# Every third residual tile of layer 1's feed-forward weights, subtracted by GpSimd instead of VectorE

### Which function is being tuned?

```python
h = jnp.square(jax.nn.relu(x @ mlp_w1[layer]))
x = layer_norm(DEEPNORM_ALPHA * x + h @ mlp_w2[layer], ln_ffn_g[layer], ln_ffn_b[layer])
```

### What does the change do?

Of the parts 2 to 63, those whose number is a multiple of three (3, 6, ..., 63, which makes 21) are given to GpSimd; VectorE keeps 43. The operation is the same subtraction on the same tiles. The one semaphore of the rests becomes two, one for each engine; TensorE waits on that of the part's maker, and the load of a slab waits on both.

```diff
+    on_pool = [J for J in range(2, PARTS) if J % 3 == 0]
+    on_dve = [J for J in range(PARTS) if J not in on_pool]
...
-            eng.wait_ge(s_wl, 4 * (n - FIRST) + 4)
+            J = 4 * (n - FIRST) + 4
+            eng.wait_ge(s_lp, sum(j < J for j in on_pool))
+            eng.wait_ge(s_ld, sum(j < J for j in on_dve))
...
+                for J in on_pool:
+                    pool.wait_ge(s_wh, J + 1)
+                    pool.tensor_tensor(wl(J), weights(J), wh(J).bitcast(F32), ALU.subtract).then_inc(s_lp, 1)
...
+                def wait_low(J):
+                    if J in on_pool:
+                        pe.wait_ge(s_lp, on_pool.index(J) + 1)
+                    else:
+                        pe.wait_ge(s_ld, on_dve.index(J) + 1)
...
-                        pe.wait_ge(s_wl, J + 1)
+                        wait_low(J)
...
                 for J in range(2, PARTS):
-                    low(J)
+                    if J in on_dve:
+                        low(J)
```

More of the change, by code:

```diff
@@ L2666, in phase_layer1 @@
         s_wh = sem("wh_done")
-        s_wl = sem("wl_done")
+        s_lp = sem("low_by_pool")
+        s_ld = sem("low_by_dve")
         s_part = sem("part_used")
@@ L2875, in second @@
                         for q in range(4):
-                            pe.wait_ge(s_wl, part("w2", s, q) + 1)
+                            wait_low(part("w2", s, q))
                     pe.wait_ge(s_hl, s + 1)
@@ L3043, in low @@
                     dve.wait_ge(s_wh, J + 1)
-                    dve.tensor_tensor(wl(J), weights(J), wh(J).bitcast(F32), ALU.subtract).then_inc(s_wl, 1)
+                    dve.tensor_tensor(wl(J), weights(J), wh(J).bitcast(F32), ALU.subtract).then_inc(s_ld, 1)
                 low(0)
```

### Where does the old version spend its time?

One profiled execution on the slowest core, in us unless ns is written; L12 is line 12 of the kernel. 1 busy time (PEld: TensorE's weight loads), 2 busy tenths in 40 slices (PEclk: granted clock), 3 DMA queues, 4 the chain that ended last, 5 costly groups with the idle time before them and its releaser, 6 DMA issues. The chain is left out here.

```text
span 1527.6 us, 21391 instructions; the slowest of 8 cores (1509.8 to 1527.6 us)
## 1 busy us (share of the span) xinstructions
PE 1331.8 (87%) x7939; PEld 1199.8 (79%) x7939; DVE 873.5 (57%) x1690; ACT 690.9 (45%) x1290; POOL 580.0 (38%) x696
## 2 busy tenths in 40 slices
PE   7899798988979988778888677898999999898897
PEld 7899798888969887657777565688999889685686
DVE  3776879889698653547665353434122222615897
ACT  4464445556443566555554223323233333124784
POOL 0001426444342017877776301934455455100000
PEclk9999899999989999879999896787899999899899
DMA  8235253242512452333222104332333333194792
GB/s 245 95 95 140 73 138 114 63 139 75 161 42 69 125 159 62 88 70 81 59 39 39 24 1 150 122 144 83 138 120 129 138 110 111 41 312 171 231 344 99
DMA packets 124973, 177.15 MB, mean 116 GB/s; under 512 B 49974, under 2 KB 107990, under 8 KB 113734
## 3 DMA queue, kind: packets, MB, share of 16 engines
q1 hardware_dynamic: 78918, 153.44, 32.2%
q10 hardware_dynamic: 45952, 22.34, 5.1%
HBM read 154.35 MB, written 21.41 MB: 115 GB/s over the span
## 5 line engine op out<-in xcount | busy, mean ns | idle before, releaser
L1461 DVE SCALAR_TENSOR_TENSOR begun<-begun 128x128 f32<-128x128 f32 (+1 forms) x664 | 275.8, 482 | 1.3 <-ACT begun L1174 0.5
L111 PE MATMUL ps<-in_xh,in_wh 128*128 128x330 f32 (+3 forms) x752 | 251.1, 336 | 10.1 <-DVE in_wl L1298 10.1
L112 PE MATMUL ps<-in_xl,in_wh 128*128 128x330 f32 (+3 forms) x752 | 242.9, 325 | 0.0
L113 PE MATMUL ps<-in_xh,in_wl 128*128 128x330 f32 (+3 forms) x752 | 242.2, 324 | 0.0
L2267 POOL TENSOR_TENSOR l_wl<-raw,l_wh 128x2048 fp32r<-128x2048 f32 x26 | 120.3, 4628 | 110.6 <-ACT l_wh L2461 110.6
L2565 DVE TENSOR_TENSOR xown<-xown_t 128x384 f32<-128x384 f32 x32 | 44.8, 1401 | 201.6 <-ACT xown_t L2494 201.6
L111 PEld LDWEIGHTS ps<-in_xh,in_wh 128*128 128x128 f32 (+2 forms) x752 | 141.7, 188 | 10.9 <-DVE in_wl L1298 10.1
L112 PEld LDWEIGHTS ps<-in_xl,in_wh 128*128 128x128 f32 (+2 forms) x752 | 141.9, 189 | 0.8
L113 PEld LDWEIGHTS ps<-in_xh,in_wl 128*128 128x128 f32 (+2 forms) x752 | 141.7, 188 | 0.3
L435 POOL TENSOR_TENSOR begun<-begun,gd_tmp 88x126 f32<-88x126 f32 (+22 forms) x217 | 97.6, 450 | 17.0
L1307 DVE TENSOR_TENSOR in_wl<-raw,in_wh 128x2048 fp32r<-128x2048 f32 (+1 forms) x26 | 61.7, 2372 | 68.8 <-ACT in_wh L1105 68.8
(11 more groups left out here) (400 smaller groups left out, 3224.0 us busy)
## 6 DMA issues: line engine op xcount, KB each, us to landing
l_w<-arg_w SPq DMA_DIRECT2D x16, 2048.0 KB, 14.5
raw<-arg_w_in SPq DMA_DIRECT2D x25, 1024.0 KB, 7.5
raw<-arg_w SPq DMA_DIRECT2D x21, 1024.0 KB, 5.0
scr<-begun ACTq DMA_DIRECT2D x52, 256.0 KB, 2.4
l_raw<-arg_w SPq DMA_DIRECT2D x11, 1024.0 KB, 5.4
xt<-rows SPq DMA_DIRECT2D x8, 768.0 KB, 10.0
raw<-arg_w_out SPq DMA_DIRECT2D x6, 1024.0 KB, 8.3
xt<-scr SPq DMA_DIRECT2D x11, 512.0 KB, 5.1
```

The lines of the kernel that those rows point to most:

```text
L111: pe.matmul(out, wh, xh, start=first, stop=False)
L112: pe.matmul(out, wh, xl, start=False, stop=False)
L113: return pe.matmul(out, wl, xh, start=False, stop=last)
L1461: ins = dve.scalar_tensor_tensor(out=out, in0=src, scalar=weight(v, j), in1=out, op0=ALU.mult, op1=ALU.add)
```

### How fast was the old version?

| | before |
|---|---|
| time, median of 3 runs | 1526.21 us |
| the profiled execution's own time | 1529.28 us |
| its span, slowest core (core 7) | 1527.6 us |
| spans of the eight cores | 1509.8 to 1527.6 us |
| mean granted TensorE clock of core 7 | 0.922 |
| TensorE matmul busy | 1331.8 us (87%) |
| VectorE busy | 873.5 us (57%) |
| ScalarE busy | 690.9 us (45%) |
| GpSimd busy | 580.0 us (38%) |
| first and last start of a weight part's high tile | 1413.0 and 1509.8 us |

### Did it help?

The kernel now needs 0.67% more time.

The changed kernel takes 1535.91 us in the median of five runs, against 1525.44 us for the kernel before on the same chip. The ratio is 1.0067, with a 95% interval from 1.0045 to 1.0088, so it is slower by about 10 us.

What follows compares the result with a forecast made beforehand. TensorE set the pace before; VectorE and GpSimd as one queue then would: 25.1 us more, less 4.6 of slack, is 20.5, or 15 with PSUM readers beside GpSimd. It took 17: 1526.2 + 17 = 1543 us, range 1533 to 1551.

Steps and rivals of the forecast that it cites:

- TensorE sets the pace: Mid-stage in layer 1's feed-forward: TensorE busy for all of 20 us, VectorE for 18.94, so side-by-side work gains nothing.
- the two engines would exclude each other: From layer 0's trace: VectorE stands still until GpSimd is done, so in the stage the work of both adds up.
- the eight operations that read PSUM: VectorE's operations in the stage, 5.5 us; if they can run beside GpSimd, the loss is 15 us.
- the forecast's own sum: Stage's loss: 25.1 us more work less 4.6 of slack, 20.5 us; 15 if the PSUM readers run beside GpSimd.
- The price of one of GpSimd's subtractions: About 2.30 us for each of 21 in the stage, 48.3 us, from 4.607 us on twice the columns.
- common queue: VectorE's and GpSimd's work in the stage added as one: 86.7 us before, 111.8 after, 25.1 more.
- VectorE's slack: VectorE's spare 5% of the stage beside TensorE, said to take back about 4.6 us of the added work.

Runs made afterwards that it cites:

- each of 11: The changed kernel with every sixth part (3, 9, ..., 63, 11 parts) on GpSimd instead of every third; 1544.81 us, no ratio.

### Why the kernel got slower by 10 us, when 17 had been forecast

**The main cause.** VectorE and GpSimd exclude each other when GpSimd works from SBUF and VectorE takes both of its operands from there. While GpSimd subtracts, such an operation of VectorE makes next to no headway. GpSimd's share was meant to shorten VectorE's queue in layer 1's feed-forward; it lengthened it, from 86.7 to 100.3 us of busy time in a stage that TensorE had filled alone in 94.3 us. TensorE then waited for VectorE (8.5 us in seven waits instead of 1.5 in one), and the stage became 106.15 us. The number that shows it: with GpSimd's share kept in full, and only VectorE's rests computed out of PSUM instead of from the weights in SBUF (which changes their values), the stage was 94.25 us and the kernel at 1.0011 of the kernel before (0.9983 to 1.0039), while on the same chip the changed kernel's stage took 106.0 us and the kernel stood at 1.0151 (1.0098 to 1.0203), about half of which lay ahead of the stage, on cores with a lower granted clock. And with VectorE keeping all 64 rests, and GpSimd doing 21 subtractions that nothing reads or waits for, the kernel took 35 us more.

The Trainium skill, on the page "SBUF — State Buffer", section "SBUF: two separate sides", says of the ports that the two engines share that they are "an exclusive lock, not a bandwidth split", and that VectorE needs them when it has two SBUF inputs while GpSimd reads SBUF. The traces agree: 2078 ns in the mean for VectorE's subtraction with two SBUF inputs, 1221 with one of them in PSUM, both beside GpSimd.

Point by point:

- **That TensorE sets the pace, and that handing work over can't gain: right.** It was busy for all of 20 us in mid-stage, so a shorter queue of VectorE had nothing to give. With VectorE's rests out of PSUM and GpSimd's share kept, VectorE was busy for only 15.4 us of the 20, and the stage was no shorter.
- **That the two engines would exclude each other, read from one pair of operations in layer 0 (2.37 us beside GpSimd, 0.56 alone): right**, for the wide subtractions too. One of 1.22 us took 3.43 and ended 1.08 us after GpSimd's.
- **That the eight operations that read PSUM can run beside GpSimd, held possible only: it is so.** They took 678 ns after and 690 before, and the four that lay wholly beside a subtraction of GpSimd took 676 to 678. With this condition the forecast's own sum was 15 us, and without it 20.5; 17 lies between. But only 2.7 of their 5.4 us fell beside GpSimd's work, so it gave back half of what was counted.
- **The price of one of GpSimd's subtractions, 2.30 us added to a common queue: mis-sized, too high by a quarter.** At its busy time of before, 1.18 us for a rest, VectorE has 43 x 1.18 = 50.9 us of rests; it showed 87.4. With the squares' 2.0 us more that makes 38.5 us over 21 subtractions, 1.83 each, though GpSimd alone takes about 2.4 for one. VectorE's held operation ends 0.14 us sooner after GpSimd's than its whole duration, which makes up to 2.9 us over 21; 2.7 us of GpSimd's time lie beside the PSUM readers, and 3.1 beside none of VectorE's operations of this stage. The rest, some 3 us, stays open. The forecast had VectorE's and GpSimd's work growing together by 25.1 us; VectorE's busy time grew by 13.6. Of the 11.5 between them 21 x 0.47 = 9.9 are this term (the PSUM readers' part included), and 1.6 that operations back to back count for 1.18 us and not for 1.220.
- **VectorE's slack, taken as 4.6 us: about right.** From the start of its first operation of the stage to the end of its last, VectorE's chain went from 89.05 us (1425.15 to 1514.20) to 99.08 (1417.51 to 1516.59), so 10.0 more for 13.6 of work: 3.6 were taken back.
- **Left out: the clock.** TensorE ran part of the last 24 products at the lower level (granted clock 0.77 over them, 1.00 before), and they took 7.31 us instead of 5.72, 1.6 more. It was so on seven of eight cores. Whether TensorE's waits caused it isn't shown: the eighth had the same wait of 2.3 us before them and kept 1.00. With the 10.0 that makes the 11.6 us by which the two profiled cores' stages differ (94.5 and 106.1). Seen from TensorE, the same 11.6 are 7.0 of waiting (8.5 instead of 1.5) and 4.6 of busy time (97.6 instead of 93.0). So 3.0 us of busy time lie earlier, where the granted clock of the stage's first sixth was 0.80 instead of 0.87. They hardly count: the chain that ended last runs for 69% of this stage through VectorE's rests, and when the changed kernel ran again on another chip, a core with 0.90 there had as long a stage (105.9 us).

The direction and the mechanism were right because the exclusion had been seen in the trace. The size was not: by the stage alone the middle of 17 was some 5 us too high, by the time 6.5, and the range held because its lower end lay only 7 us above the kernel before. The 1.6 us of the clock, which the forecast left out, made the price's error look smaller; that is luck.

### What carries over to other kernels?

Before elementwise work goes from VectorE to GpSimd, look in the trace for a place where both already run, and compare VectorE's duration there with that of the same operation alone; if it ends just after GpSimd's, expect their times to add. Here 1.2 us were taken from VectorE and 1.8 given back each time. The Trainium skill warns of the same on the page "Perfetto Trace Analysis", section "Optimizing Scalar/DVE Operations": offloading between those two "might not help"; in this case it cost 0.7%. What VectorE reads from PSUM didn't collide, so the share that GpSimd can take without loss depends on what VectorE has to do meanwhile.

### What did the runs show of the hardware?

The exclusion works both ways: GpSimd's subtraction of 128 x 1024 took 2418 ns in the mean beside PSUM-reading rests of VectorE, and 2810 beside SBUF-reading ones. And its price depends on how busy VectorE is: 1.83 us of VectorE's time for each of 21 subtractions, when its queue was never empty in mid-stage, but 1.2 us for each of 11, when VectorE still waited for ScalarE for 14.4 us. With those 11 TensorE lost no more than 0.3 us in waits, and the stage took 97.3 to 97.7 us, against 96.2 and 96.7 on two cores at the same mean granted clock of 0.95 that left GpSimd idle; at a clock of 1.00 throughout it wasn't measured.

Two cores with the same last waits can be granted different clocks: after a wait of 2.3 us seven cores of the changed kernel had 0.77 over the last 24 products, and one had 1.00.
